# One block instead of two: the gate/up products and the output product of a feed-forward

## The chip, the cores and the metric

The kernel runs on one core of one Trainium2 chip. The core has TensorE (PE, matrix products), VectorE (DVE), ScalarE (ACT), GpSimd (POOL) and SyncE (SP, which issues most of the transfers here). Each engine has its own instruction queue and works it off in order; engines meet only at semaphores. The metric is the device time of one execution in microseconds, the median of several runs.

## The reference, cut to what matters

The model is two stacks of mixers, attentions and feed-forwards over 256 tokens of width 1024, all in float32. The change touches the four feed-forwards of the second stack, each of which computes

```python
h = rms_norm(x, g_before)                    # 256 x 1024
h = silu(h @ w_gate) * (h @ w_up)            # 256 x 2816
x = x + 0.5 * rms_norm(h @ w_down, g_after)  # 256 x 1024
```

In the order of execution they are called ffa0, ffb0, ffa1 and ffb1 here. ffb0 is followed at once by ffa1; the others have mixers, attentions or the final store behind them.

## The kernel before, in words

Each float32 product is made of three matmuls on rounded parts: a high part and a low part (the rest) of both operands, high times high, high times low and low times high. So weights have to be split into the two parts on VectorE before TensorE may use them, and so have the hidden activations.

**Weights.** All weight tiles of the program stand in one plan. SP loads them into a ring of four slots (`feed`): a slot is loaded anew when the tile four places earlier has been used up (`tile_freed`, a count of the signal `produced`). `split_next` on VectorE waits for the load, waits until the high buffer of two tiles before is free, makes the high part (the cast of L453) and then the low part (the subtraction of L456).

**Gate and up (`ffn`).** There are 22 hidden chunks of 128 columns. Weight tile f holds chunk f of gate and of up, so TensorE makes 44 products m of 24 matmuls each (L3549 to L3551), 256 columns wide, into the eight PSUM banks in turn; product m ends with an increment of `produced`. For each chunk VectorE scales the gate (L3572), waits for ScalarE's silu (L3562), multiplies by up and so empties the bank (L3584, signal `evacuated`), splits one more weight tile (`split_next`, L453 and L456), and then makes the high and low part of the hidden chunk (L3589, L3592, two increments of `columns_split`). In chunk 20 the tile that it splits is already the first tile of the output weights; in chunk 21 there is no tile to split.

**Output (`land`).** The output has 4 column tiles j of 256, two halves b of the tokens, and 22 chunks of depth that come in 3 weight tiles t of 8, 8 and 6 chunks: 12 weight tiles, 48 + 48 + 36 matmuls per j (L868 to L870). Banks are (2j + b) modulo 8 when there is a gain row behind the product, as here. SP first loads the gain row of 4 KB to all partitions (`load_row`, L1156), then (where a `fill` is given, in all feed-forwards but ffb1) 1 MB of stored memory columns, then goes on with weight tiles. ScalarE begins with a table load for the square root. VectorE first splits until the second output tile is done, then waits for the gain row, then goes through the 12 tiles: when both halves of a column tile are ready it multiplies them by the gain (L939), and after each weight tile it splits the next one.

**Order around the change.** `step` opens a block (a stretch of code for all engines) or goes on in the one that is open. When it is left without `hold`, the block is closed: every engine drains and all engines meet before any of them starts the next block. The profile puts these meetings at L396. `ffn` opens its step without `hold`, so all engines meet between the last chunk and the output product; `land` then opens a new block, which it holds open for the first part of the next stage where there is one.

The lines that the prediction speaks of: the split waits (L448 and L452), `feed` (L411), the step (L387), the split of the second output tile (L925), the wait for the gain row (L929), and in `ffn` the step at L3529 and its product loop.

Of the kernel before, what the change touches and what calls it, by code (L numbers as in the profile page):

```python
# [25 lines left out]
KC = D // P  # L26
# [16 lines left out]
FF_CHUNKS = D_FF // P  # L43
# [63 lines left out]
class Kit:  # L107
# [670 lines left out]
        self.pending, self.unsquared, self.first_norm = False, False, False  # L778

    def land(self, xT, kc, nxt=None, dst=None, post=None, factor=1.0, unscaled=False, also=None, late_half=False, fill=None,  # L780
             lead=None):

        per = -(-kc // KC)
        tiles = D // WIDTH
# [18 lines left out]
        def bank(j, b):  # L803
            return self.ps[:, (j * NB + b) % depth, 0:WIDTH]
# [4 lines left out]
        with self.step(hold=nxt is not None) as block:  # L809
            @block.sync  # L810
            def _(sp):
                if post is not None:
                    self.load_row(sp, post)
                if also is not None:
                    also(sp)
                if fill is not None:
                    sp.dma_start(self.memory_home, self.kept_memory_2).then_inc(self.memory_in.sem, 16)
                    self.memory_in.adds(16)
                self.feed(sp)
                if fill is not None:  # L820
                    self.store_side(sp, sides)

            @block.tensor
            def _(pe):
                def beside(first, last):
                    if fill is not None:
                        if first == 0:

                            pe.wait_ge(self.memory_in.sem, memory_loaded)

                            pe.wait_ge(self.tile_out.sem, self.tile_out.start + LATE_BANK + SIDE_BANKS)

                            pe.wait_ge(self.squared.sem, self.squared.start + LATE_BANK + SIDE_BANKS)
                        self.multiply_side(pe, u0 + first, u0 + last, bank_at=LATE_BANK)
                ahead = 1 if per > 1 else 0

                def first_tile(b, chunks, opens, closes):
                    w_high, w_low = self.weights(pe, first)
                    x = slice(b * P, (b + 1) * P)
                    for c in chunks:  # L840
                        pe.matmul(bank(0, b), high[:, c, x], w_high[:, c, :], start=opens and c == chunks[0], stop=False)
                        pe.matmul(bank(0, b), high[:, c, x], w_low[:, c, :], start=False, stop=False)
                        mm = pe.matmul(bank(0, b), low[:, c, x], w_high[:, c, :], start=False, stop=closes and c == chunks[-1])
                    if closes:
                        mm.then_inc(self.produced.sem, 1)
                if lead is not None:
                    lead(pe, first_tile)
                for j in range(0 if lead is None else 1, tiles):
                    for t in range(per):
                        if j == tiles - 1 and t == per - 1:  # L850
                            beside(0, ahead)
                        w_high, w_low = self.weights(pe, first + j * per + t)
                        n = w_high.shape[1]
                        if late_half and j == 0 and t == 1:

                            pe.wait_ge(self.columns_split.sem, self.columns_split.start)
                        for b in range(NB):
                            if t == 0 and post is None and j * NB + b >= depth:

                                pe.wait_ge(self.landed.sem, self.landed.start + j * NB + b - depth + 1)  # L860
                            if t == per - 1 and b == 1 and post is None and j:

                                pe.wait_ge(self.landed.sem, self.landed.start + j * NB)
                                self.turn(pe, j - 1)
                            x = slice(b * P, (b + 1) * P)
                            for c in range(n):
                                k = t * KC + c
                                pe.matmul(bank(j, b), high[:, k, x], w_high[:, c, :], start=k == 0, stop=False)  # L868
                                pe.matmul(bank(j, b), high[:, k, x], w_low[:, c, :], start=False, stop=False)  # L869
                                mm = pe.matmul(bank(j, b), low[:, k, x], w_high[:, c, :], start=False, stop=k == kc - 1)  # L870
                            if t == per - 1 or b == NB - 1:
                                mm.then_inc(self.produced.sem, 1)
                beside(ahead, 3)
                for j in range(tiles - 1 if post is None else 0, tiles if nxt is not None else 0):

                    pe.wait_ge(self.landed.sem, self.landed.start + (j + 1) * NB)
                    if post is not None:

                        pe.wait_ge(self.squared.sem, self.squared.start + tiles * NB)
                    self.turn(pe, j)  # L880
                    if j == 1:
                        beside(3, 4)
                if fill is not None:

                    pe.wait_ge(self.side_out.sem, s0 + 2)
                self.produced.adds((per + 1) * tiles)
# [453 lines left out]
def weight_order(ins):  # L1340
# [46 lines left out]
    attention(1)  # L1387
    w = ins["ev_w_in_2"][0]
    ffn(0, 0)
    receptance = tiles_of(w, 0, RW_IN)  # L1390
    add(tiles_of(w, RW_IN, 3840) + [receptance[c // 2] for c in RW_ORDER[0::2]])
    add_whole(memory_tiles_2(ins, 0)[LATE:])
    add_streamed(tiles_of(ins["ev_w_out_2"][0], 0, D))
    attention_2(0)
    ffn(0, 1)
    w = ins["od_w_in_2"][0]
    ffn(1, 0)
    add_streamed(tiles_of(w, 0, DSA_IN))
    add(tiles_of(w, DSA_IN, 1992))
# [2118 lines left out]
def ffn(k, l, i, nxt):  # L3518

    post = 1 if i == 0 else 7  # L3520
    hidden = k.take(FF_CHUNKS, T)
    hidden_parts = (k.part_of(k.take(FF_CHUNKS, T)), k.part_of(hidden))
# [3 lines left out]
    for t in range(FF_CHUNKS):  # L3526
        k.tile_freed[first + t] = (k.produced, k.produced.start + 2 * (t + 1))
    high, low = k.hT
    with k.step() as block:  # L3529
        @block.sync  # L3530
        def _(sp):
            k.feed(sp)
# [65 lines left out]
        k.evacuated.adds(FF_CHUNKS)  # L3598
        k.columns_split.adds(2 * FF_CHUNKS)
    fill = ("11", FILLS["ff", l, i]) if ("ff", l, i) in FILLS else None  # L3600
    k.land(hidden_parts, FF_CHUNKS, nxt, post=f"norm_g_{l}{post}", factor=0.5, unscaled=True, fill=fill)
    k.top = 0


# [1677 lines left out]
```

## Time and profile before

| what | value |
|---|---|
| device time, median of 3 runs | 3336.78 us (3333.92 to 3338.46) |
| the profiled execution, span from its first to its last instruction | 3328.2 us |
| TensorE busy in the span | 2865.4 us, 86% |
| VectorE busy in the span | 2442.2 us, 73% |
| ffa0: gate/up products, then output product | 2037.5 to 2163.2 us, then 2164.8 to 2228.8 us |
| ffb0 | 2554.8 to 2682.2 us, then 2683.8 to 2747.8 us |
| ffa1 | 2754.8 to 2881.3 us, then 2882.9 to 2947.1 us |
| ffb1 | 3131.4 to 3254.2 us, then 3256.9 to 3318.4 us |

For the profiled execution the records hold its span and no other time of its own; the median of the runs is 8.6 us above that span, which is the start and the end of the execution outside the instructions. The rows of a timeline give the start, the duration, the engine, the source line, what is written and read, and in brackets how long the engine was idle before the row and what ended that. Matmuls are pipelined: one lasts 0.28 us by the profile, but the next starts some 0.11 to 0.12 us after it, so lengths are taken from start to start.

### The profile page before, as it was taken

The numbers are of one execution on the slowest core, as the hardware profiler recorded it, in microseconds if no ns is written. First come the engines' busy times: TensorE is split into PE (matmuls) and PEld (weight loads), VectorE is DVE, ScalarE is ACT, GpSimd is POOL, SyncE is SP. The second block draws the span as 40 slices with busy tenths as digits, with TensorE's granted clock in tenths as the row PEclk, the third lists the DMA queues.
The fourth block names the chain that finished last, engine by engine and source line by source line (L and its number), as shares of the span: only waits on it lengthen the run. The fifth ranks groups of instructions, "written<-read, shape, count | busy, mean of one in ns | idle before, by whom it ended". The sixth has DMA issues, their size and how long they took to land. (4 is left out here: it accounts for less than half of the span.)

```text
span 3328.2 us, 44584 instructions
## 1 busy us (share of the span) xinstructions
PE 2865.4 (86%) x17520; PEld 2258.9 (68%) x17520; DVE 2442.2 (73%) x4649; ACT 770.8 (23%) x1992; POOL 624.8 (19%) x520
## 2 busy tenths in 40 slices
PE   8999977777777889777777777999998999998898
PEld 8889843333332788533333326999887999997798
DVE  7455677777777976777777768868747868767786
ACT  4222212222222343222222222011323001023300
POOL 0000044444445000344444450000000000000000
PEclk9999998989888999988888888999999999999999
DMA  6454599999999635999999996664215666652464
GB/s 204 148 170 152 171 403 421 415 415 415 405 400 421 211 104 194 368 419 413 419 413 394 404 421 235 187 203 146 67 39 155 184 199 183 195 181 88 136 192 145
DMA packets 470274, 868.25 MB, mean 261 GB/s; under 512 B 18864, under 2 KB 398640, under 8 KB 402352
## 3 DMA queue, kind: packets, MB, share of 16 engines
q0 software_dynamic: 73728, 536.90, 39.1%
q1 hardware_dynamic: 396048, 328.24, 31.2%
q8 instruction: 139, 2.28, 0.3%
q14 instruction: 71, 0.58, 0.1%
q10 hardware_dynamic: 288, 0.24, 0.0%
HBM read 855.89 MB, written 9.44 MB: 260 GB/s over the span
## 5 line engine op out<-in xcount | busy, mean ns | idle before, releaser
L2759 PE MATMUL banks<-arena,arena 128*128 128x512 f32 x1744 | 912.0, 681 | 331.0 <-ACT arena L2834 330.8
L2759 PEld LDWEIGHTS banks<-arena,arena 128*128 128x128 f32 x1744 | 370.2, 219 | 854.3 <-issue 451.1
L2717 POOL DMA_INDIRECT arena<-in_peer_uv,arena x512 | 619.8, 1211 | 1326.6 <-PE banks L2759 668.2
L2992 DVE CUSTOM_DVE_ANT_0 arena<-arena,normed 128x1024 f32<-128x1024 f32 x512 | 625.5, 1222 | 247.5 <-DMA arena<-in_peer_uv,arena 245.5
L456 DVE TENSOR_TENSOR weight_ring_part<-weight_ring,weight_high_parts 128x2048 fp32r<-128x2048 f32 (+2 forms) x244 | 539.9, 2213 | 8.4
L3549 PE MATMUL banks<-normed_columns_part,weight_high_parts 128*128 128x256 f32 x1408 | 395.9, 281 | 3.6 <-DVE weight_ring_part L456 2.9
L3550 PE MATMUL banks<-normed_part,weight_high_parts 128*128 128x256 f32 x1408 | 393.7, 280 | 0.0
L3551 PE MATMUL banks<-normed_columns_part,weight_ring_part 128*128 128x256 f32 x1408 | 393.6, 280 | 0.0
L453 DVE CAST weight_high_parts<-weight_ring 128x2048 fp32r<-128x2048 f32 (+2 forms) x244 | 289.8, 1188 | 99.3 <-PE banks L870 72.4
L868 PE MATMUL banks<-weight_high_parts,arena_part 128*128 128x256 f32 x1200 | 339.0, 283 | 19.2 <-PEq L396 17.1
L869 PE MATMUL banks<-weight_ring_part,arena_part 128*128 128x256 f32 x1200 | 336.1, 280 | 0.0
L870 PE MATMUL banks<-weight_high_parts,arena_part 128*128 128x256 f32 x1200 | 336.0, 280 | 0.0
L3549 PEld LDWEIGHTS banks<-normed_columns_part,weight_high_parts 128*128 128x128 f32 x1408 | 267.2, 190 | 5.2 <-DVE weight_ring_part L456 3.7
L3551 PEld LDWEIGHTS banks<-normed_columns_part,weight_ring_part 128*128 128x128 f32 x1408 | 266.6, 189 | 0.0
L3550 PEld LDWEIGHTS banks<-normed_part,weight_high_parts 128*128 128x128 f32 x1408 | 265.3, 188 | 0.1
L868 PEld LDWEIGHTS banks<-weight_high_parts,arena_part 128*128 128x128 f32 x1200 | 227.4, 189 | 22.4 <-issue 19.8
L1044 PE MATMUL banks<-normed_columns_part,weight_high_parts 128*128 128x256 f32 x816 | 235.3, 288 | 7.8 <-DVE weight_ring_part L456 4.2
L1045 PE MATMUL banks<-normed_part,weight_high_parts 128*128 128x256 f32 x816 | 229.4, 281 | 0.0
L1046 PE MATMUL banks<-normed_columns_part,weight_ring_part 128*128 128x256 f32 x816 | 229.3, 281 | 0.0
L869 PEld LDWEIGHTS banks<-weight_ring_part,arena_part 128*128 128x128 f32 x1200 | 227.8, 190 | 0.1
L870 PEld LDWEIGHTS banks<-weight_high_parts,arena_part 128*128 128x128 f32 x1200 | 227.7, 190 | 0.0
L2834 ACT ACTIVATE arena<-constants,arena 128x128 f32<-128x128 f32 x436 | 141.7, 391 | 245.4 <-DVE arena L3003 243.2
(599 smaller groups left out, 4266.5 us busy)
## 6 DMA issues: line engine op xcount, KB each, us to landing
weight_ring<-in_ffn_w_gate SPq DMA_DIRECT2D x88, 512.0 KB, 3.7
weight_ring<-in_ffn_w_up SPq DMA_DIRECT2D x88, 512.0 KB, 4.8
weight_ring<-in_ev_w_in SPq DMA_DIRECT2D x33, 1024.0 KB, 5.6
weight_ring<-in_ffn_w_down SPq DMA_DIRECT2D x32, 1024.0 KB, 5.2
weight_ring<-in_od_w_in SPq DMA_DIRECT2D x23, 1024.0 KB, 5.3
weight_ring<-in_xa_wkv SPq DMA_DIRECT2D x16, 1024.0 KB, 5.5
weight_ring<-in_peer_wq SPq DMA_DIRECT2D x16, 1024.0 KB, 14.7
weight_ring<-in_ev_w_out SPq DMA_DIRECT2D x12, 1024.0 KB, 5.7
```

The lines of the kernel that those rows point to most:

```text
L453: dve.tensor_copy(high, w).then_inc(self.split.sem, 1)
L456: dve.tensor_tensor(low, w, high.bitcast(F32), ALU.subtract).then_inc(self.split.sem, 1)
L868: pe.matmul(bank(j, b), high[:, k, x], w_high[:, c, :], start=k == 0, stop=False)
L869: pe.matmul(bank(j, b), high[:, k, x], w_low[:, c, :], start=False, stop=False)
L870: mm = pe.matmul(bank(j, b), low[:, k, x], w_high[:, c, :], start=False, stop=k == kc - 1)
L1044: pe.matmul(bank, w_high[:, c, w], high[:, c, :], start=c == 0, stop=False)
L2717: pool.indirect_dma_start(out=ring[:, slot(i, s), :], out_offset=None, in_=table, in_offset=bass.IndirectOffsetOnAxis(ap=index[:, i % 2, s ...
L2759: mm = pe.matmul(k.ps[:, 2 * b + half, :], diag[:, g % 2, s, :], v, start=n == b * PEER_TOPK, stop=n == last_mixed[b])
L2992: dve.tensor_tensor_reduce(out=ring[:, here, 0:D], in0=ring[:, here, 0:D], in1=k.xn[:, i % NB, :], scale=1.0, scalar=0.0, op0=ALU.mult, op ...
L3549: pe.matmul(bank, w_high[:, c, w], high[:, c, :], start=c == 0, stop=False)
L3550: pe.matmul(bank, w_high[:, c, w], low[:, c, :], start=False, stop=False)
L3551: mm = pe.matmul(bank, w_low[:, c, w], high[:, c, :], start=False, stop=c == KC - 1)
```

## The change

The gate/up step of `ffn` keeps its block open, so no meeting of the engines stands between it and the output product, and `land` gets a new argument `behind_gate`, given by `ffn` alone. With it SP waits, before it loads the gain row, until the sums of squares of the norm ahead of the feed-forward are formed (ScalarE uses the memory of the gain row for them). TensorE waits in the first column tile (j = 0) before each weight tile t until the parts of the hidden chunks of that tile are split: `columns_split.start` is the count when all 22 chunks are done, with two increments each, and 2 * (22 - 8t - n) is subtracted, so tile 0 asks for chunks 0 to 7, tile 1 for chunks 0 to 15 and tile 2 for all. Ahead of tile 0 it also waits until chunk 20 is evacuated (all but one of the increments of `evacuated`), since its banks 0 and 1 held the products 40 and 41.

```diff
-    def land(..., late_half=False, fill=None, lead=None):
+    def land(..., late_half=False, fill=None, lead=None, behind_gate=False):
 ...
             @block.sync
             def _(sp):
+                if behind_gate:
+                    self.behind(sp, self.squared)
                 if post is not None:
                     self.load_row(sp, post)
 ...
                         w_high, w_low = self.weights(pe, first + j * per + t)
                         n = w_high.shape[1]
+                        if behind_gate and j == 0:
+                            pe.wait_ge(self.columns_split.sem, self.columns_split.start - 2 * (kc - t * KC - n))
+                            if t == 0:
+                                pe.wait_ge(self.evacuated.sem, self.evacuated.start - 1)
 ...
 def ffn(k, l, i, nxt):
 ...
-    with k.step() as block:
+    with k.step(hold=True) as block:
 ...
-    k.land(hidden_parts, FF_CHUNKS, nxt, post=f"norm_g_{l}{post}", factor=0.5, unscaled=True, fill=fill)
+    k.land(hidden_parts, FF_CHUNKS, nxt, post=f"norm_g_{l}{post}", factor=0.5, unscaled=True, fill=fill,
+           behind_gate=True)
```

## Rows read from the trace of the kernel before

**Rows 1.** The page's head.
```profile
span 3328.2 us, 44584 instructions
```

**Rows 2.** Waits of TensorE: who waited for whom, total us, times, longest.
```profile
PE banks L868 <- PEq L396: 17.1, 10, 2.7
```

**Rows 3.** Timeline of TensorE, ffa0, its end, first output tiles: start, us, line, idle before.
```profile
2162.95 0.28 PE L3551 MATMUL banks<-normed_columns_part,weight_ring_part 128*128 128x256 f32 x1
2164.79 0.36 PE L868 MATMUL banks<-weight_high_parts,arena_part 128*128 128x256 f32 x1 [1.56 <-PEq L396]
...
2170.52 0.28 PE L868 MATMUL banks<-weight_high_parts,arena_part 128*128 128x256 f32 x1
...
2176.17 0.28 PE L868 MATMUL banks<-weight_high_parts,arena_part 128*128 128x256 f32 x1
```

**Rows 4.** Timeline of TensorE, first output matmul of ffb0 and of ffa1.
```profile
2683.80 0.36 PE L868 MATMUL banks<-weight_high_parts,arena_part 128*128 128x256 f32 x1 [1.57 <-PEq L396]
...
2882.91 0.36 PE L868 MATMUL banks<-weight_high_parts,arena_part 128*128 128x256 f32 x1 [1.57 <-PEq L396]
```

**Rows 5.** Timeline of TensorE, ffb1, its end and first output tiles.
```profile
3253.91 0.28 PE L3551 MATMUL banks<-normed_columns_part,weight_ring_part 128*128 128x256 f32 x1
3256.86 0.55 PE L868 MATMUL banks<-weight_high_parts,arena_part 128*128 128x256 f32 x1 [2.67 <-PEq L396]
...
3263.86 0.28 PE L868 MATMUL banks<-weight_high_parts,arena_part 128*128 128x256 f32 x1
...
3269.30 0.28 PE L868 MATMUL banks<-weight_high_parts,arena_part 128*128 128x256 f32 x1
```

**Rows 6.** Three stretches: us, busy us of PE, PEld, DVE, ACT, POOL, clock, DMA, GB/s.
```profile
2163.20:2228.80 65.60, 64.04 (x538) 63.83 (x538) 42.60 (x34) 4.82 (x16) 0.00 (x0) 1.00 0.63 205
2947.10:3131.40 184.30, 157.21 (x1139) 144.22 (x1138) 138.66 (x325) 68.31 (x212) 0.00 (x0) 0.95 0.40 125
3256.80:3260.00 3.20, 3.14 (x15) 3.17 (x16) 3.04 (x2) 1.49 (x2) 0.00 (x0) 0.51 1.02 365
```

**Rows 7.** Timeline of VectorE, ffa0, last chunk and first output tiles.
```profile
2163.26 0.42 DVE L3584 TENSOR_TENSOR arena<-arena,banks 128x256 f32<-128x256 f32 x1 [0.77 <-PE banks L3551]
...
2164.05 0.43 DVE L3592 TENSOR_TENSOR arena_part<-arena,arena_part 128x256 fp32r<-128x256 f32 x1
2164.86 1.23 DVE L453 CAST weight_high_parts<-weight_ring 128x2048 fp32r<-128x2048 f32 x1 [0.39 <-PEq L396]
2166.12 2.29 DVE L456 TENSOR_TENSOR weight_ring_part<-weight_ring,weight_high_parts 128x2048 fp32r<-128x2048 f32 x1
2171.47 0.96 DVE L453 CAST weight_high_parts<-weight_ring 128x1536 fp32r<-128x1536 f32 x1 [3.06 <-DMA gain_row<-in_rows]
2172.47 1.76 DVE L456 TENSOR_TENSOR weight_ring_part<-weight_ring,weight_high_parts 128x1536 fp32r<-128x1536 f32 x1
```

**Rows 8.** Timeline of VectorE, ffb1, splits of output tiles 0 and 1.
```profile
3251.49 2.29 DVE L456 TENSOR_TENSOR weight_ring_part<-weight_ring,weight_high_parts 128x2048 fp32r<-128x2048 f32 x1
...
3256.92 1.23 DVE L453 CAST weight_high_parts<-weight_ring 128x2048 fp32r<-128x2048 f32 x1 [0.39 <-PEq L396]
3258.19 2.29 DVE L456 TENSOR_TENSOR weight_ring_part<-weight_ring,weight_high_parts 128x2048 fp32r<-128x2048 f32 x1
```

**Rows 9.** Timeline of SP's issues, ffa0.
```profile
2163.26 0.37 SPq L426 DMA_DIRECT2D weight_ring<-in_ffn_w_down  x1
2164.75 0.34 SPq L1156 DMA_DIRECT2D gain_row<-in_rows  x1
```

**Rows 10.** Timeline of VectorE, ffb0, split of output tile 2.
```profile
2690.66 0.96 DVE L453 CAST weight_high_parts<-weight_ring 128x1536 fp32r<-128x1536 f32 x1 [3.23 <-DMA gain_row<-in_rows]
```

**Rows 11.** The 12 transfers that read in_rows: time from issue to landing.
```profile
DMA to landing us min/median/max: 3.7/5.4/12.2
```

**Rows 12.** Timeline of TensorE, ffa0, inside the gate/up products.
```profile
2100.80 0.35 PE L3549 MATMUL banks<-normed_columns_part,weight_high_parts 128*128 128x256 f32 x1
2101.00 0.28 PE L3550 MATMUL banks<-normed_part,weight_high_parts 128*128 128x256 f32 x1
```

More of the change, by code:

```diff
@@ L780, in land @@
     def land(self, xT, kc, nxt=None, dst=None, post=None, factor=1.0, unscaled=False, also=None, late_half=False, fill=None,
-             lead=None):
+             lead=None, behind_gate=False):
         per = -(-kc // KC)
```

## The prediction

> **What bounds the kernel now.** I read the page's head first: a span of 3328.2 us [rows 1]. The changed code runs in four short places, so shares of the whole span say nothing; the next view is what TensorE waited for. There the output matmuls of L868 waited ten times, 17.1 us in all, for L396, the meeting of the engines at the end of a block [rows 2]. Only some of these belong to the feed-forwards, so I went to TensorE's timeline at their ends. TensorE is the engine to look at there: in the output stretch of ffa0 it is busy 64.04 of 65.60 us, VectorE 42.60 [rows 6]. The reader is to see three gaps of the same size, 1.56, 1.57 and 1.57 us in ffa0, ffb0 and ffa1 [rows 3, 4], and a longer one of 2.67 us in ffb1 [rows 5], after which TensorE's granted clock over the next 3.2 us is 0.51, its lower level of 1.2 GHz [rows 6]. In ffa0 the clock over the whole output stretch, gap included, is 1.00.
>
> The second thing to see is what holds the meeting up. It is VectorE, which empties the bank of the last chunk after TensorE's last matmul and then makes its two parts: in ffa0 from 2163.26 to 2164.48 [rows 7]. The first output tile needs only chunks 0 to 7, so this wait is for nothing that it reads.
>
> **The change, part by part: what goes.** Lengths are from matmul start to matmul start. In ffa0 the last gate/up matmul starts at 2162.95 and the first output matmul at 2164.79, 1.84 us later; undisturbed it would follow after 0.12 us (an output tile of 48 matmuls takes 2176.17 - 2170.52 = 5.65 us, 0.118 each). That frees 1.72 us. The first tile after the gap takes 2170.52 - 2164.79 = 5.73 us, 0.08 more. So 1.80 us in ffa0 [rows 3], and the same in ffb0 and ffa1, whose gaps differ by 0.01 us [rows 4]: 5.40 us.
>
> In ffb1 the last gate/up matmul starts at 3253.91 and the second output tile at 3263.86, 9.95 us later. Undisturbed it is 0.11 + 5.44 = 5.55 us, with 3269.30 - 3263.86 = 5.44 us for a tile. So gap and low clock together cost 4.40 us, of which the low clock is 7.00 - 5.44 = 1.56 us [rows 5].
>
> **What is late next.** Tile 0 needs its split. In ffb1 that ends at 3251.49 + 2.29 = 3253.78 [rows 8], and TensorE would want it at 3253.91 + 0.11 = 3254.02: 0.24 us to spare. Its other two waits cost nothing: chunks 0 to 7 were split many chunks ago, and chunk 20's bank is emptied in VectorE's queue ahead of that same split.
>
> Tile 1 is split by VectorE behind the last chunk's parts. In the trace of before this split also waited 0.39 us for the meeting; without it, it ends in ffa0 at 2166.12 + 2.29 - 0.39 = 2168.02 [rows 7], and TensorE asks for it at 2163.07 + 5.65 = 2168.72: hidden by tile 0, 0.70 us to spare. In ffb1 VectorE runs further behind: the split ends at 3258.19 + 2.29 - 0.39 = 3260.09 [rows 8], TensorE asks at 3254.02 + 5.44 = 3259.46. So here a new wait of 0.63 us comes up, 0.65 us with its release, and of the 4.40 us 3.75 are left. The gap that stays is well under the 1.56 us that ffa0 passed at full clock, so I put no low clock behind it.
>
> Tile 2 is split behind the wait for the gain row. In ffa0 VectorE waited 3.06 us for it, until 2171.47, and the split ended at 2172.47 + 1.76 = 2174.23 [rows 7]. TensorE will now ask at 2163.07 + 2 x 5.65 = 2174.37: 0.14 us to spare if the row lands when it did. In ffb0 the wait ended at 2690.66 [rows 10], the split 2.76 us later at 2693.42, and TensorE asks at 2683.80 - 1.72 + 11.30 = 2693.38, 0.04 us earlier. SP issued the gain row 1.49 us after the last weight tile of its ring [rows 9]; without the meeting it follows after about 0.4 us, up to 1.1 us sooner. Landing unchanged costs 0.04 us, landing sooner costs nothing; I take 0. In ffb1 no memory columns follow, and a landing as late as ffa0's (2171.47 - 2164.75 = 6.72 us after issue), from an issue at about 3254.6, is at 3261.3, ahead of the 3262.8 at which tile 2's split has to begin.
>
> The Trainium skill (DMA: Bandwidth & Descriptors, section Queues, rings and completion order) says that on each DMA engine the descriptors of a ring are consumed in ring order. By that rule the gain row cannot overtake the 1 MB weight tile issued just before it, which has not moved, so landing sooner would be worth little; the 3.06 us that VectorE waited agree with a row stuck behind that tile. The sum by it would be 0.04 us less.
>
> Tile 2's wait for the last chunk's parts is met: in VectorE's queue they stand ahead of tile 1's split. SP's new wait for the squares is for sums formed at the start of the feed-forward, and only the gain row, memory columns and later weight tiles stand behind it: 0. ScalarE's table load moves up beside matmuls, and its next work is the finished output tile: 0. The added wait instructions of TensorE (four per feed-forward) could each show as a short hitch. The trace has one, 0.20 us between two starts in place of 0.12 [rows 12]; bounds 0 to 0.08 x 16 = 1.3 us, and I take 0, since tile boundaries with a wait on a finished split show none [rows 3].
>
> **Sum.** 3 x 1.80 + 3.75 = 9.15 us. The profiled execution goes from 3328.2 to 3319.1 us of span; the median of the runs lies 8.6 us above that span, so 3336.78 - 9.15 = 3327.6 us. That is 0.27%, and about 0.2%, 6.7 us, is what a measurement of this kernel can tell from no change.
>
> **The rivals.**
>
> *The matmul pitch flips.* The same 48 matmuls take 5.65 us in ffa0 and 5.44 us in ffb1 at the same granted clock [rows 3, 5]: 0.118 against 0.113 us each. A hitch as short as 0.20 us stands in the middle of ffa0's products [rows 12], and the change takes one pause out and puts another in, so the slow or fast rhythm may be left at another place. For it: the difference is 0.0044 x 1584 = 7.0 us for a whole feed-forward (1056 + 528 matmuls), as large as the forecast. Against: in three of the gaps nothing else changes, and up to ffa0's end the program is as it was. One whole feed-forward gained: 3320.6; one lost: 3334.6. Only ffb1's output after its new wait lost: 480 x 0.0044 = 2.1 us, 3329.7, which I keep with the forecast.
>
> *The time is given back later.* Between ffa1 and ffb1 TensorE is busy 157.21 of 184.30 us, at a mean clock of 0.95 [rows 6]: there are pauses in which an earlier start can be waited away, and low-clock stretches that can come out longer. One such stretch cost 1.56 us in ffb1 [rows 5]; three more of them give 3327.6 + 4.7 = 3332.3. Against: all of the work behind a feed-forward hangs on its end, so it should move up as a whole.
>
> *The gain row comes late, and the kernel slower.* VectorE works its queue in order: behind the wait of L929 stand the splits of all tiles from 2 on. From a landing 7.9 us after its issue (2174.37 - 2.76 - 2163.7) every microsecond is one for TensorE. The longest landing of such a row was 12.2 us [rows 11]; at that, tile 2 would be 12.2 - 7.9 = 4.3 us late in each of the first three feed-forwards and 3254.6 + 12.2 + 2.76 - (3260.1 + 5.44) = 4.0 us in ffb1, 16.9 us in all: 3344.5. Against: ffa0's row took 6.72 us [rows 7, 9] with the same transfers around it.
>
> *The wait stays where it was.* If TensorE were held until the last chunk is split after all, only the meeting itself would go, about 0.3 us of each gap (2164.79 - 2164.48 in ffa0 [rows 3, 7]): 1.2 us, 3335.6. Against: tile 0 asks for a count that leaves out 14 chunks.
>
> **How the numbers follow.** Forecast 0.50, own range 3325 to 3330. Pitch 0.18, half each way. Given back later 0.20. Late row 0.06. Wait stays 0.06. Faster: 0.50 + 0.09 + 0.03 of the time given back = 0.62. Slower: 0.06. Within 0.2%: 0.32. The range is 3320.5 to 3335.5: half of the lucky pitch is below it, and the late row and the ends of the cases near no change are above.
>
> **What would show it.** At the end of ffa0, ffb0 and ffa1 the first L868 matmul has to start 0.12 us after the last L3551, with no row of L396 between. In ffb1 the first L868 follows likewise, and the second tile waits about 0.65 us for L456, with a granted clock of 1.00. The wait for the gain row should still be there on VectorE, and end before tile 2 is wanted. Outside the feed-forwards every stage should keep its length. I am wrong if TensorE waits for L456 at tile 2 by more than a few tenths, if the pitch of a stretch has changed, or if a stage behind a feed-forward is longer by what was saved.

## The result and the profile after

The changed kernel takes 3313.03 us (median of 7 runs, 3309.41 to 3318.16) against 3333.92 us of the kernel before on the same chip (7 runs, 3320.61 to 3338.46): a ratio of 0.9946 [0.9935, 0.9956], 18.0 us less (14.7 to 21.7). The text goes by this ratio of the record; the two medians by themselves are 20.9 us apart. The forecast was 9.15 us less, at 3327.6 us with a range down to 3320.5. The sign is right, and the time lies below the range. The same two kernels were compared twice more, on other chips: 0.9955 [0.9937, 0.9973] and 0.9963 [0.9950, 0.9977], that is 15.0 and 12.3 us less. The median of before was there 3326.7 and 3324.8 us, so the three runs that the forecast started from (3336.78) were at its high end.

The profiled execution after has this span, and it took 3309.41 us, 1.8 us more than the span (before: [rows 1]):

```profile
span 3307.6 us, 44552 instructions
```

The waits of TensorE after (who waited for whom, total us, times, longest):

```profile
PE banks L877 <- PEq L396: 9.7, 6, 2.7
```

L877 is L868 of before, nine lines lower; L879 and L3560 are L870 and L3551. Against [rows 2] four waits and 7.4 us are gone. The four feed-forwards' 1.56, 1.57, 1.57 and 2.67 us [rows 3 to 5] add up to 7.37.

The timeline of TensorE after, at the end of ffa0, ffb0 and ffb1: the last gate/up matmul and the first output matmuls of tiles 0, 1 and 2 (start, duration, engine, line, idle before):

```profile
2156.68 0.28 PE L3560 MATMUL banks<-normed_columns_part,weight_ring_part 128*128 128x256 f32 x1
2156.80 0.28 PE L877 MATMUL banks<-weight_high_parts,arena_part 128*128 128x256 f32 x1
...
2162.83 0.39 PE L877 MATMUL banks<-weight_high_parts,arena_part 128*128 128x256 f32 x1 [0.22 <-DVE weight_ring_part L456]
...
2168.39 0.28 PE L877 MATMUL banks<-weight_high_parts,arena_part 128*128 128x256 f32 x1
...
2671.39 0.28 PE L3560 MATMUL banks<-normed_columns_part,weight_ring_part 128*128 128x256 f32 x1
2671.51 0.29 PE L877 MATMUL banks<-weight_high_parts,arena_part 128*128 128x256 f32 x1
...
2676.97 0.28 PE L877 MATMUL banks<-weight_high_parts,arena_part 128*128 128x256 f32 x1
...
2682.41 0.28 PE L877 MATMUL banks<-weight_high_parts,arena_part 128*128 128x256 f32 x1
...
3236.97 0.28 PE L3560 MATMUL banks<-normed_columns_part,weight_ring_part 128*128 128x256 f32 x1
3237.08 0.28 PE L877 MATMUL banks<-weight_high_parts,arena_part 128*128 128x256 f32 x1
...
3243.12 0.38 PE L877 MATMUL banks<-weight_high_parts,arena_part 128*128 128x256 f32 x1 [0.22 <-DVE weight_ring_part L456]
...
3248.67 0.28 PE L877 MATMUL banks<-weight_high_parts,arena_part 128*128 128x256 f32 x1
```

Three things are to be seen. The gap is gone everywhere: the first output matmul starts 0.11 or 0.12 us after the last gate/up matmul. The short wait at tile 1 stands in ffb1, as forecast, but also in ffa0, where 0.70 us to spare were expected. And the output tiles have another length than before: in ffb0 2682.41 - 2676.97 = 5.44 us, in ffa0 2168.39 - 2162.83 = 5.56 us with the end of the wait in it, where [rows 3] had 5.65. The *pitch*, the time from one matmul to the next at the same granted clock, is 0.113 us in one and 0.118 us in the other, and it changed. The added waits of TensorE cost 0.02 us at most where nothing is waited for: the first tile of ffb0 takes 2676.97 - 2671.51 = 5.46 us, the second 5.44.

The stretches after that answer to [rows 6] (us, busy us of PE, PEld, DVE, ACT, POOL, granted clock, DMA share, GB/s):

```profile
2156.70:2219.40 62.70, 62.48 (x540) 62.07 (x539) 43.32 (x37) 5.23 (x17) 0.00 (x0) 1.00 0.65 215
2929.10:3114.50 185.40, 158.95 (x1140) 145.84 (x1140) 138.96 (x326) 68.28 (x212) 0.00 (x0) 0.93 0.40 124
3237.00:3240.20 3.20, 3.20 (x30) 3.20 (x29) 2.54 (x7) 1.91 (x3) 0.00 (x0) 1.00 0.54 171
```

The output stretch of ffa0 lasts 62.70 us in place of 65.60. The stages between ffa1 and ffb1 last 185.40 in place of 184.30 us. The output of ffb1 starts at a granted clock of 1.00, its upper level of 2.4 GHz, in place of 0.51.

### The profile page after: what moved, and what is told of

Read it like the earlier page. It is cut to its first block and busy times, and to the rows that moved or that the text cites. A ratio compares the mean times of both kernels' runs of the same rounds, so it can differ in the third digit from the quotient of the medians.

```text
span 3307.6 us, 44552 instructions
## 1 busy us (share of the span) xinstructions
PE 2866.0 (87%) x17520; PEld 2250.9 (68%) x17520; DVE 2440.9 (74%) x4649; ACT 770.4 (23%) x1992; POOL 623.9 (19%) x520
## 5 line engine op out<-in xcount | busy, mean ns | idle before, releaser
L2768 PE MATMUL banks<-arena,arena 128*128 128x512 f32 x1744 | 922.3, 688 | 318.5 <-ACT arena L2843 318.1
L3560 PE MATMUL banks<-normed_columns_part,weight_ring_part 128*128 128x256 f32 x1408 | 392.6, 279 | 0.0
L877 PE MATMUL banks<-weight_high_parts,arena_part 128*128 128x256 f32 x1200 | 335.8, 280 | 11.9 <-PEq L396 9.7
L879 PE MATMUL banks<-weight_high_parts,arena_part 128*128 128x256 f32 x1200 | 333.2, 278 | 0.0
L3560 PEld LDWEIGHTS banks<-normed_columns_part,weight_ring_part 128*128 128x128 f32 x1408 | 266.3, 189 | 0.0
L877 PEld LDWEIGHTS banks<-weight_high_parts,arena_part 128*128 128x128 f32 x1200 | 226.4, 189 | 14.9 <-issue 11.8
L879 PEld LDWEIGHTS banks<-weight_high_parts,arena_part 128*128 128x128 f32 x1200 | 226.2, 188 | 0.0
```

The lines of the kernel that those rows point to most:

```text
L2768: mm = pe.matmul(k.ps[:, 2 * b + half, :], diag[:, g % 2, s, :], v, start=n == b * PEER_TOPK, stop=n == last_mixed[b])
L3560: mm = pe.matmul(bank, w_low[:, c, w], high[:, c, :], start=False, stop=c == KC - 1)
```

## The experiments

Each is one edit of the changed kernel, beside runs of the kernel before on the same chip. "Fast" and "slow" below are the two pitches: 48 matmuls in 5.44 or in 5.65 us. An output product of the first three feed-forwards lasts 61.7 us at the one and 63.7 to 63.9 us at the other, one of ffb1 some 2 us less. A gate/up product can begin fast and turn slow on its way, so its length lies anywhere from 122.3 to 128.0 us; it is called by the pitch at its end (ffa0 of before, 125.45 us, ends slow, and so does ffb0 of after, 123.83 us).

**Both kernels again (a1_before, a2_after, a3_after, a4_before),** unedited, to see which lengths belong to a kernel and which to an execution.

> The kernel before once more, unchanged, for a second profile. Theory P (a seamless boundary also leaves the output product at the fast matmul pitch, where the meeting leaves it at the slow one): the output products of ffa0, ffb0 and ffa1 again start some 1.84 us after the last gate/up matmul and again run at a pitch near 118 ns, so about 63.7 us each. Theory L (the pitch of a stretch is chance, and the changed kernel's profile was a lucky one): some of the three run at 113 ns here, about 61.6 us. Ratio to before 1.000 by both.

> The changed kernel once more, unchanged, for a second profile. Theory P: all four output products at a pitch near 113 ns (61.6 us in ffb0 and ffa1, 62.3 in ffa0 and 60.4 in ffb1 with its wait), whatever the pitch of the gate/up products ahead of them; ratio 0.9946 as measured. Theory L: some output products at 118 ns, up to 2.2 us longer each, and a ratio nearer to 0.997.

> The changed kernel a third time, for a further profile and ratio. From the last gate/up matmul to the last output matmul, by the profiles so far: 61.75 us where gate/up ran slow, 62.4 to 64.3 us where it ran fast, in ffb1 60.5 or 62.7 us; the pitch turns over at all four boundaries. These stretches account for some 13 us less than in the kernel before, ratio 0.996. If something else of the change saves as well, the ratio stays at 0.9946 (18 us) and other stages are shorter than in the kernel before of the same call.

> The kernel before a third time, for a further profile. The same stretches: 63.5 to 66.8 us in ffa0, ffb0 and ffa1, 64.0 to 64.4 us in ffb1, with gaps of 1.84 us behind slow and 2.9 us behind fast gate/up products, and output products that come out at either pitch. Gate/up products 122.4 to 127.7 us each in both kernels, by chance. Ratio 1.000.

Measured: before against itself 0.9998 [0.9986, 1.0011] and 0.9998 [0.9988, 1.0008]; the two ratios of after stand above. The spans are 3321.1 and 3318.5 us (before), 3306.1 and 3314.4 us (after). The timeline of TensorE in a1_before, the same program as before, ends ffb0 and ffa1 so:

```profile
2677.86 0.28 PE L3551 MATMUL banks<-normed_columns_part,weight_ring_part 128*128 128x256 f32 x1
2680.75 0.36 PE L868 MATMUL banks<-weight_high_parts,arena_part 128*128 128x256 f32 x1 [2.61 <-PEq L396]
...
2686.27 0.28 PE L868 MATMUL banks<-weight_high_parts,arena_part 128*128 128x256 f32 x1
...
2691.71 0.28 PE L868 MATMUL banks<-weight_high_parts,arena_part 128*128 128x256 f32 x1
...
2872.29 0.28 PE L3551 MATMUL banks<-normed_columns_part,weight_ring_part 128*128 128x256 f32 x1
2875.24 0.35 PE L868 MATMUL banks<-weight_high_parts,arena_part 128*128 128x256 f32 x1 [2.67 <-PEq L396]
...
2880.96 0.28 PE L868 MATMUL banks<-weight_high_parts,arena_part 128*128 128x256 f32 x1
...
2886.62 0.28 PE L868 MATMUL banks<-weight_high_parts,arena_part 128*128 128x256 f32 x1
```

The gaps are 2680.75 - 2677.86 = 2.89 and 2.95 us, where [rows 4] had 1.57 us idle in both. Behind ffb0 the output is fast (2691.71 - 2686.27 = 5.44), behind ffa1 slow (5.66). In this execution both gate/up products ran fast (122.96 and 122.56 us from first to last matmul, against 127.12 and 126.25 in the trace of before). TensorE is then further ahead of VectorE at the end, and the meeting, which waits for VectorE, takes 1.1 us longer. So gap and pitch are no constants of the program: in the kernel before they can come out otherwise in each execution. In a2_after all four outputs were expected to be fast (theory P), but that of ffb1 turned slow behind its wait (62.67 us in the measure of the table below, where a fast one has 60.5).

The same view by length gives the table on which the rest stands: us from the start of the last gate/up matmul to the start of the last output matmul, in three profiles of each kernel.

| | ffa0 | ffb0 | ffa1 | mean of these | ffb1, mean |
|---|---|---|---|---|---|
| before | 65.58, 65.72, 63.55 | 65.58, 64.59, 64.67 | 65.72, 66.82, 65.72 | 65.33 | 64.31 |
| after | 62.44, 61.74, 64.40 | 61.75, 61.75, 61.75 | 61.75, 62.43, 64.26 | 62.47 | 61.02 |

3 x 2.86 + 3.29 = 11.9 us less. Of these 3 x 2.09 + 2.84 = 9.1 us are gaps and 3 x 0.77 + 0.45 = 2.8 us shorter output products. ffb1 by itself is 64.24, 64.36, 64.32 us before and 60.54, 62.67, 59.86 after. With the closed and open boundaries of b2 and b3 below added, the difference comes to 11.3 us. The gate/up products of the first three feed-forwards are equal on average, 124.86 against 124.63 us; those of ffb1 are 122.58 and 124.14 us, one of the three after having ended slow.

**One block, but wait for all chunks (b1_all_chunks).** Takes the meeting away and leaves out the wait by groups.

```diff
-  pe.wait_ge(self.columns_split.sem, self.columns_split.start - 2 * (kc - t * KC - n))
+  pe.wait_ge(self.columns_split.sem, self.columns_split.start)
```

> The changed kernel, but TensorE waits ahead of the first output weight tile until all 22 chunks are split, not only 8; the engines still don't meet. Terms of the forecast alone: the gap at the boundaries comes back except for the meeting's own 0.3 us, so 1.5 us in the feed-forwards whose gate/up ran slow and 2.6 us (and the low clock behind it) in those that ran fast; ratio 0.999 to 1.000. Theory P: besides, the output products go back to 118 ns behind the pause. Rival T (the saving comes from fewer, longer blocks of code and not from the wait): the ratio stays near 0.995 and the stages ahead of ffa0 are fast too.

Measured: 1.0004 [0.9994, 1.0013]; span 3319.9 us. Its timeline of TensorE at the end of ffa0:

```profile
2158.05 0.28 PE L3560 MATMUL banks<-normed_columns_part,weight_ring_part 128*128 128x256 f32 x1
2159.68 0.36 PE L877 MATMUL banks<-weight_high_parts,arena_part 128*128 128x256 f32 x1 [1.35 <-issue]
...
2165.41 0.28 PE L877 MATMUL banks<-weight_high_parts,arena_part 128*128 128x256 f32 x1
...
2171.06 0.28 PE L877 MATMUL banks<-weight_high_parts,arena_part 128*128 128x256 f32 x1
```

and VectorE's last part of the last chunk:

```profile
2159.16 0.42 DVE L3601 TENSOR_TENSOR arena_part<-arena,arena_part 128x256 fp32r<-128x256 f32 x1
```

The gap is 1.63 us where [rows 3] had 1.84, and the output is slow here and in ffa1, fast in ffb0. VectorE is done at 2159.58 and TensorE starts 0.10 us later; with the meeting it was 0.31 us (2164.79 - 2164.48, [rows 3, 7]). So one block is worth 0.2 us per feed-forward, and the rest of the gap was VectorE's last chunk. The saving is that of the wait by groups.

**The change in ffb1 alone (b2_ffb1_only), and in the other three alone (b3_first_three).**

```diff
-    with k.step(hold=True) as block:
+    with k.step(hold=(l, i) == (1, 1)) as block:
 ...
-           behind_gate=True)
+           behind_gate=(l, i) == (1, 1))
```

and `!=` in both places for the second.

> The change in ffb1 alone; the other three feed-forwards close their block as before. By the profiles of before and after, ffb1's boundary and output product got 2.84 + 0.85 = 3.7 us shorter, so about -3.7 us, ratio 0.999. Theory P: the output products of ffa0, ffb0 and ffa1 stay at 118 ns. Theory L: they are mixed.

> The change in ffa0, ffb0 and ffa1; ffb1 closes its block as before. By single stretches with known pitch, a boundary is worth 1.8 us where gate/up ran slow and about 2.4 us where it ran fast, and 2.0 us more where the output product would have run slow behind the meeting (8 of 12 so far) and runs fast now: 3 x (2.1 + 1.3) = 10 us, ratio 0.997. By the forecast's own terms 5.4 us, ratio 0.9984. ffb1 as in the kernel before: a gap of 2.9 us and a first tile of 7.0 us at the low clock. If the whole 15 to 18 us of the change is in the first three, 0.995.

Measured: 0.9997 [0.9987, 1.0007], 1 us less (4.3 less to 2.3 more), and 0.9968 [0.9953, 0.9983], 10.6 us less (5.7 to 15.6). In the profile of b2 ffb1 went from 64.24 to 60.50 us, 3.74 us less and just the forecast's 3.75, but the ratio doesn't resolve it. Together the two give 11.6 us, near the 11.9 of the table, though their intervals are several us wide.

**Extra matmuls at the boundary (d1_one_extra, d2_two_extra).** Is the pitch set by how many matmuls have gone before (odd or even)? One or two more, into a bank that nobody reads then, ahead of tile 0.

```diff
                             if t == 0:
                                 pe.wait_ge(self.evacuated.sem, self.evacuated.start - 1)
+                                for _ in range(1):
+                                    pe.matmul(self.ps[:, 7, 0:WIDTH], high[:, 0, 0:P], w_high[:, 0, :], start=True, stop=True)
```

> The changed kernel with one extra matmul between the last gate/up product and the first output tile of each feed-forward (operands of the output product, result into bank 7, where nothing reads it). So far the output product behind a boundary without a pause began at the other pitch than the gate/up product had, in 9 of 9 boundaries of three profiles. Theory S (PE carries a state that flips with every matmul of a series, and the change of operands at the boundary shifts it by one): one more matmul shifts it back, so slow gate/up gives a slow output product and fast gate/up a fast first tile, in all four; the output products that follow a slow gate/up are 2.1 us longer than in the changed kernel. Theory C (chance): mixed. Theory O (the change of operands alone turns the pitch over): it flips as in the changed kernel. The matmul itself is 0.11 us, 0.5 us in all. Ratio to before 0.995 to 0.998 by S.

> The same with two extra matmuls per boundary. Theory S: the state is back where the changed kernel has it, so the pitch turns over at all four boundaries again (slow gate/up, fast output product). Theory O: the same. Theory C: mixed. Ratio to before as the changed kernel's, 0.995, by S and O.

Measured: 0.9958 [0.9942, 0.9974] in both; spans 3306.5 and 3315.3 us. The timeline of TensorE in d1 at the end of ffa0, the extra matmul being L864:

```profile
2160.87 0.28 PE L3562 MATMUL banks<-normed_columns_part,weight_ring_part 128*128 128x256 f32 x1
2160.99 0.29 PE L864 MATMUL banks<-weight_high_parts,arena_part 128*128 128x256 f32 x1
2161.11 0.28 PE L879 MATMUL banks<-weight_high_parts,arena_part 128*128 128x256 f32 x1
...
2166.56 0.28 PE L879 MATMUL banks<-weight_high_parts,arena_part 128*128 128x256 f32 x1
...
2172.00 0.28 PE L879 MATMUL banks<-weight_high_parts,arena_part 128*128 128x256 f32 x1
```

The gate/up products were slow here (127.97 us) and the output is fast (5.45 and 5.44), as without the extra matmul. All eight boundaries of d1 and d2 turn the pitch over as before. The count theory falls.

**Other offsets in the buffers (s1_down_offset, s2_gate_offset).** Each weight tile lies at one of two offsets in its slot; which of them depends on the slot's number and on whether the tile is in the list `streamed`. The output tiles are in that list, the gate/up tiles are not. s1 takes the output tiles out of it, s2 puts the gate/up tiles in.

```diff
-        add([tiles_of(g, ...)[n] + tiles_of(u, ...)[n] for n in ...])            # s2
+        add_streamed([tiles_of(g, ...)[n] + tiles_of(u, ...)[n] for n in ...])
-        add_streamed(tiles_of(ins["ffn_w_down_2"][l, i], 0, D))                  # s1
+        add(tiles_of(ins["ffn_w_down_2"][l, i], 0, D))
```

> The changed kernel, with the output weight tiles of the feed-forwards kept at the other of their two offsets (32 words) in each slot, as the gate/up tiles are. So far the pitch turned over at all 20 boundaries without a pause, whether or not extra matmuls stood there, so it goes with the change of operands. Theory A (which pitch a state of PE gives depends on the offsets of the two operands to each other): without the change of offset the pitch stays what it was at the boundary, slow gate/up giving a slow output product and fast a fast one, and where it was fast the wait at the second tile is about 0.65 us. Rival R (it goes with the roles, weights from stationary to moving operand, and not with addresses): it turns over as before. Ratio 0.995 to 0.998 by A, 0.995 by R.

> The changed kernel, with the gate/up weight tiles at the other offset instead, as the output tiles are. Theory A: the pitch stays at the boundary, too. If one offset is simply the better one, the gate/up products are slow throughout or fast throughout (127 or 122.5 us each). Rival R: it turns over. Ratio between 0.992 and 1.000, by the pitch of 4 x 1056 matmuls, 4.4 ns each.

Measured: s1 0.9963 [0.9949, 0.9978], s2 0.9989 [0.9979, 1.0000]. The timeline of TensorE in s1, ends of ffa0 and ffb0:

```profile
2154.82 0.28 PE L3560 MATMUL banks<-normed_columns_part,weight_ring_part 128*128 128x256 f32 x1
2154.93 0.28 PE L877 MATMUL banks<-weight_high_parts,arena_part 128*128 128x256 f32 x1
...
2160.97 0.39 PE L877 MATMUL banks<-weight_high_parts,arena_part 128*128 128x256 f32 x1 [0.43 <-DVE weight_ring_part L456]
...
2166.74 0.28 PE L877 MATMUL banks<-weight_high_parts,arena_part 128*128 128x256 f32 x1
...
2676.45 0.28 PE L3560 MATMUL banks<-normed_columns_part,weight_ring_part 128*128 128x256 f32 x1
2676.57 0.28 PE L877 MATMUL banks<-weight_high_parts,arena_part 128*128 128x256 f32 x1
...
2682.22 0.28 PE L877 MATMUL banks<-weight_high_parts,arena_part 128*128 128x256 f32 x1
...
2687.88 0.28 PE L877 MATMUL banks<-weight_high_parts,arena_part 128*128 128x256 f32 x1
```

In ffb0 slow gate/up products (126.90 us) are followed by a slow output (5.65, 5.66); in the changed kernel such a boundary gave a fast one. In ffa0 products that end fast (123.57 us) are followed by a fast first tile: 2160.97 - 2154.93 = 6.04 us, less the 0.60 that the wait adds (0.43 idle + 0.28 for the matmul before - 0.11), is 5.44. In all four boundaries of s1 the pitch stays what it was. In s2 the gate/up products run slow in all four feed-forwards, 126.5 to 127.4 us. The stretch of one in ffb0 (columns as in [rows 6]):

```profile
2552.20:2678.70 126.50, 124.93 (x1059) 124.36 (x1059) 107.60 (x138) 14.34 (x33) 0.00 (x0) 1.00 0.66 184
```

That is 0.119 us for each of 1059 matmuls at a granted clock of 1.00, and behind it the output is fast four times of four (61.6, 61.6, 61.6 and 59.7 us). The timeline of TensorE at the end of that stretch:

```profile
2678.69 0.28 PE L3560 MATMUL banks<-normed_columns_part,weight_ring_part 128*128 128x256 f32 x1
2678.80 0.28 PE L877 MATMUL banks<-weight_high_parts,arena_part 128*128 128x256 f32 x1
...
2684.25 0.28 PE L877 MATMUL banks<-weight_high_parts,arena_part 128*128 128x256 f32 x1
...
2689.69 0.28 PE L877 MATMUL banks<-weight_high_parts,arena_part 128*128 128x256 f32 x1
```

The boundaries of s1 (none of four turned, where 32 of 32 did in the other profiles without a pause there) show that what the pitch does at the boundary depends on where the operands lie. s2 shows less: four gate/up products that end slow can be chance, since 25 of 52 did so in the other profiles. My plain rule (both products in the same list: the pitch stays; in different lists: it turns) holds in s1 and fails in s2, where it was to stay.

**No wait at tile 1 (v1_split_first).** VectorE splits tile 1 ahead of the last chunk's parts.

```diff
-                k.split_next(dve, k.taken + 1)
+                k.split_next(dve, k.taken + (2 if f == FF_CHUNKS - 1 else 1))
```

> The changed kernel, but VectorE splits the second output weight tile before it makes the two parts of the last chunk, not behind them, so 0.67 us sooner. The wait of 0.4 to 0.5 us at the second output tile, which stands wherever the gate/up products ran fast, should go. By the forecast's terms -0.4 us in each such feed-forward, about -1 us. By the pitch: fast gate/up products then give an output product that is slow to its end, since no wait turns it back (it did so in 7 of 12), so up to +2 us in these; together within 0.1% of the changed kernel, ratio to before 0.995 to 0.996.

Measured: 0.9961 [0.9946, 0.9977], span 3307.5 us: not to be told from the change. Its timeline of TensorE, first matmuls of tiles 0 to 2 in ffa0:

```profile
2158.27 0.28 PE L877 MATMUL banks<-weight_high_parts,arena_part 128*128 128x256 f32 x1
...
2163.92 0.28 PE L877 MATMUL banks<-weight_high_parts,arena_part 128*128 128x256 f32 x1
...
2169.58 0.28 PE L877 MATMUL banks<-weight_high_parts,arena_part 128*128 128x256 f32 x1
```

The wait is gone, but behind fast gate/up products the output now stays slow to its end (63.80 us). With the wait it becomes fast again in 7 of 14 cases. The wait costs 0.4 us and brings 2 us in half of the cases, a difference of some 0.6 us that the ratio can't resolve. None of these versions is faster than the changed kernel.

## Why the prediction was wrong, step by step

**The step that failed** is "So 1.80 us in ffa0, and the same in ffb0 and ffa1, whose gaps differ by 0.01 us: 5.40 us". It took the lengths of one execution for constants. In that execution all three gate/up products ended slow. Where two profiles have the same pitch on both sides the term holds: ffa0 of b2 (gate/up slow, output fast, block closed) is 63.55 us, ffa0 of a2 (slow, fast, change in) 61.74, a difference of 1.81. But in 3 of 9 cases before the products were fast and the gap was 2.89 to 2.95 us, which makes the mean gap saved 2.09 in place of 1.72: 1.1 us more over the three.

**The pitch rival was in the text, and its argument against ("in three of the gaps nothing else changes") was wrong.** The last matmul of gate/up and the first of the output stand side by side after the change, and there the pitch turns over. With the offsets as they are this was so at 28 of 28 boundaries without a pause (of after, a2, a3, b2, b3, d1, d2 and v1), and at the four of s2. Behind products that end slow the whole output is fast. Behind fast products the first tile is slow, and behind the wait at tile 1 it went on fast in 7 of 14 cases. Behind the meeting or the wait of b1 there was no such order in the first three feed-forwards: 6 of 15 outputs fast, 9 slow. By the profiles this turns 1.15 us that the forecast had beside the gaps (3 x 0.08 + 1.56 - 0.65) into 2.8. The hitch of [rows 12] that the rival spoke of is where ffa0 of before turned from fast to slow. I had priced the rival at half a chance each way for a whole feed-forward; what the change does is pair the two products, so that no feed-forward is slow in both.

**The sum.** 11.9 us in the table is 9.15 + 1.1 + 1.65. The three ratios weighted by their intervals give about 0.9953, 15.7 us. The table rests on nine values of a kind that scatter by some 1 us each, and the ratio has about 3 us of its own, so the two don't contradict each other; what of the 4 us between them is real stays open. By themselves the steps of the table would leave the time in the range: 3333.92 - 11.9 is 3322.0 us, above 3320.5. It is the part of this pair's 18.0 us that stays open that carried it below. s1 shows a difference of the same sign: by its profile the four stretches are 4.9 us shorter than in the mean of before (255.4 against 260.3), by its ratio it is 12.3 us shorter (7.3 to 17.0). The first pair of traces, 20.6 us apart, is not the change alone: 8.0 us are gaps and 6.6 us output products at another pitch; of the rest 4.4 us are gate/up products at another pitch and 4.9 us lie ahead of ffa0, where the program is the same (ffa0 begins at 2037.5 in the one and 2032.6 in the other; over all profiles at 2031 to 2040). Whether that is chance isn't shown. The three profiles of before begin ffa0 at 2036.4 to 2040.2 (mean 2038.0), the eleven of the changed kernel and its variants at 2031.2 to 2037.3 (mean 2033.5), and the 4.5 us between the means are as large as what is open. Against a cause in the change: b1_all_chunks and b2_ffb1_only begin it as early (2032.3 and 2033.7), and their ratios show no such gain.

**ffb1** came out as forecast in the first pair: from 64.24 [rows 5] to 60.54 us, 3.70 less against 3.75 (3.29 in the mean of the table). The low clock behind the gap is gone. The new wait at tile 1 was put at 0.63 us and measures 0.39 (6.04 - 5.65) behind a slow first tile; in s1, with a fast one as I had assumed, it is 6.04 - 5.44 = 0.60.

**Tile 1 in ffa0.** 0.70 us to spare were worked out for gate/up products that end slow, and behind these no wait stands at tile 1 in any profile; behind fast products TensorE is about 1 us further ahead (the gaps of 2.9 against 1.84 us show it), and ffa0 waits as ffb1 does.

**The gain row and tile 2.** I expected 0, with 0.14 us to spare. VectorE's timeline after, ffa0, splits of tiles 1 and 2:

```profile
2160.49 2.29 DVE L456 TENSOR_TENSOR weight_ring_part<-weight_ring,weight_high_parts 128x2048 fp32r<-128x2048 f32 x1
2163.56 0.96 DVE L453 CAST weight_high_parts<-weight_ring 128x1536 fp32r<-128x1536 f32 x1 [0.78 <-DMA gain_row<-in_rows]
2164.56 1.76 DVE L456 TENSOR_TENSOR weight_ring_part<-weight_ring,weight_high_parts 128x1536 fp32r<-128x1536 f32 x1
```

and SP's issues there:

```profile
2156.99 0.37 SPq L426 DMA_DIRECT2D weight_ring<-in_ffn_w_down  x1
...
2157.40 0.58 SPq L1165 DMA_DIRECT2D gain_row<-in_rows  x1
```

The split of tile 2 is done at 2166.32 and wanted at 2168.39: 2.07 us to spare. The row is issued 0.41 us after the weight tile, 1.08 us sooner than the 1.49 of [rows 9], and VectorE's wait for it ends 6.57 us after the tile's issue (2163.56 - 2156.99) in place of 8.21 (2171.47 - 2163.26, [rows 7, 9]). In ffb0 it is 6.61 in place of 8.40, but in ffa1 the row landed 7.3 us after the tile's issue before (5.8 us after its own at 2882.86) and 6.7 after. So the sooner issue was worth 0.6 to 1.8 us of landing. From the Trainium skill (DMA: Bandwidth & Descriptors, section Queues, rings and completion order) I had drawn, by ring order, that it would be worth little. For ffa0 and ffb0 these rows don't bear that out. The tile ahead of the row was issued at the same place and landed 5.2 us after its issue in both traces of ffa0. The row landed behind it in both, but 3.0 us behind it before (8.21 - 5.2) and 1.4 us after. So I also read the 3.06 us of VectorE's wait wrongly: the tile was down when most of them still lay ahead. The rival of the late row is refuted.

**Given back later** is not seen: in the first pair the stages between the feed-forwards were 3.2 us longer after, but they vary in length from one execution to the next. In the mean of three profiles of each kernel they are 326.1 us after against 325.1 from ffa0 to ffb0, and 185.1 against 184.6 from ffa1 to ffb1, within that scatter, and the savings by the ratios are larger than the table's 11.9 us, not smaller. **The wait that stays where it was** is what b1 builds on purpose: 1.0004, no gain.

**The base.** I added 8.6 us to the span, as the start and the end of an execution. Where a profiled execution has a time of its own, only 1.8 us lie around the span; the rest is that the three runs were longer executions than the profiled one. Their median was 2.9 us above that of the seven (3336.78 against 3333.92).

## What to carry to other kernels

A stretch that one trace shows three times alike may still come out otherwise in another execution: before a gap is priced from one profile, look at what the matmuls on both sides cost each, and whether the same program shows them so a second time. A meeting at the end of a block costs little by itself (0.2 us here); what it costs is the slowest engine's tail, and that grows when the fast engine gets faster. A wait by groups, which asks only for what the first tile reads, takes that tail away; merging the blocks alone does not.

## What the runs showed of the hardware that was not expected

Weight loads and matmuls of one shape (128 x 256) run back to back at one of two pitches, 0.113 or 0.118 us (5.44 or 5.65 us for 48), both at a granted clock of 1.00. In these profiles a stretch kept its pitch until a pause or a change of operands. At tile 1, a start 0.26 to 0.50 us after the one before was enough to set a slow pitch anew (7 of 14 fast afterwards), and in s1, 0.71 us after it, a fast pitch turned slow three times of three. Inside the gate/up products the pitch changed 15 times in the 14 profiles, each time from fast to slow and at a hitch of 0.13 to 0.19 us between two starts. Whether the pitch turns at the change of operands depends on the offsets of the tiles (s1) and not on the number of matmuls (d1, d2). It isn't the offset of a single tile, since that alternates from slot to slot while the pitch stays. The rule of it stays open.

The low clock of 1.2 GHz came behind the gaps of 2.7 to 2.95 us in ffb1, four times of four (before, a1, a4, b1). It did not come behind the 2.9 us gaps of ffb0 and ffa1 (a1 twice, a4 and b2 once). Two stretches of a1_before, behind the gaps of ffa1 and ffb1, both of 2.95 us (columns as in [rows 6]):

```profile
2875.20:2878.40 3.20, 3.16 (x27) 3.19 (x28) 3.06 (x2) 1.48 (x2) 0.00 (x0) 1.00 1.09 357
3249.60:3252.80 3.20, 3.17 (x15) 3.20 (x16) 3.07 (x2) 1.48 (x2) 0.00 (x0) 0.51 1.02 363
```

27 matmuls against 15 in the same 3.20 us, with the same gap ahead and the same busy time on the other engines. The one stretch has the upper level of 2.4 GHz, the other the lower one in nearly all of it. The length of the gap alone doesn't decide it. In ffb1 of b3, where the block is closed but the gate/up products ran slow, the gap was 1.85 us, not the 2.9 us that I had expected, and the clock stayed at its upper level.
